# Taking the constant products off TensorE during the expert routing

### Which function is being tuned?

```python
def hier_moe(h, w_group, b_group, w_router, b_router, w_gate, w_up, w_down):
    lg = jnp.einsum('bsd,dg->bsg', h, w_group).astype(f32) + b_group.astype(f32)
    pg = jax.nn.softmax(lg, axis=-1)
    g_onehot = jax.nn.one_hot(jnp.argmax(lg, axis=-1), MOE_GROUPS, dtype=f32)
    pg_top = jnp.sum(pg * g_onehot, axis=-1)
    le = jnp.einsum('bsd,de->bse', h, w_router).astype(f32) + b_router.astype(f32)
    le = le.reshape(h.shape[0], h.shape[1], MOE_GROUPS, MOE_EXPERTS_PER_GROUP)
    le_g = jnp.einsum('bsge,bsg->bse', le, g_onehot)
    top_v, top_i = lax.top_k(le_g, MOE_TOPK)
    ...
    def per_seq(args):
        xs, gs = args
        a = jnp.einsum('sd,edf->sef', xs, w_gate)
        u = jnp.einsum('sd,edf->sef', xs, w_up)
        hid = jax.nn.silu(a) * u * gs[..., None].astype(xs.dtype)
        return jnp.einsum('sef,efd->sd', hid, w_down)
```

### What was edited?

`keep_busy` and its two calls per expert layer are taken out. Nothing else changes; no result depends on what they wrote.

```diff
-            def keep_busy(b, n):
-
-                for _ in range(n):
-                    mm(bank[b][:, :], ones, const[:, 0:512], start=True, stop=True)
-
...
                 g = G_MOE + layer
                 route_transposes(layer, 1)
                 route_products(layer, 1)
-                keep_busy((0, 7)[layer], 2)
                 pe.wait_ge(const_ready, 6)
...
                 mm(rank[:, 2 * NE:3 * NE], ones_b[:, :], hot_b[:, 1, :], start=False, stop=True).then_inc(rank_done, 1)
-                keep_busy((0, 7)[layer], 2)
```

### Where does the old version spend its time?

The page is one execution under the profiler, slowest core; times in us unless marked ns, Lnnn a source line. Parts: engine busy times, 40 slices in busy tenths (PEclk is TensorE's granted clock), DMA queues, the critical chain, the costliest instruction groups (busy, mean ns, idle before and its releaser), DMA issues.

```text
span 736.8 us, 12271 instructions
## 1 busy us (share of the span) xinstructions
PE 618.9 (84%) x5140; PEld 415.0 (56%) x5140; DVE 279.3 (38%) x661; ACT 200.5 (27%) x465; POOL 7.9 (1%) x13
## 2 busy tenths in 40 slices
PE   5999999999886585866999999988999868686583
PEld 5987888655553352433888866676655425243240
DVE  4575365722211202103937568764422220220104
ACT  5344453121110100103624269751211010010101
POOL 0000000000000000000001000000000000000000
PEclk8999999899998998999999999999999999798987
DMA  9969249999999999999999553025999999999992
GB/s 311 388 184 398 73 171 386 384 405 407 372 416 418 418 414 419 415 411 378 295 218 311 199 217 127 3 66 221 368 422 367 391 420 413 422 416 414 418 400 83
DMA packets 67459, 238.73 MB, mean 324 GB/s; under 512 B 14153, under 2 KB 18513, under 8 KB 51025
## 3 DMA queue, kind: packets, MB, share of 16 engines
q1 hardware_dynamic: 67408, 238.02, 84.4%
HBM read 236.96 MB, written 1.05 MB: 323 GB/s over the span
## 4 chain that ended last, share of the span: by engine, by line
PE 51%; issue 30%; DMA 14%; DVE 2%; ACT 1%; SPq 1%; DVEq 0%; POOLq 0%; POOL 0%; ACTq 0%
PE banks L1605 17%; DMA ring<-in_moe_w_gate 9%; PE banks L1833 7%; PE banks L1650 4%; DMA ring<-in_moe_w_up 3%; PE banks L1572 3%; PE banks L1783 2%; PE banks L2066 2%; PE banks L1876 1%; PE banks L1794 1%; PE banks L2084 1%; PE banks L1953 1%; PE banks L2102 1%; DMA ring<-in_mlstm_w_in 1%; PE banks L1581 1%
## 5 line engine op out<-in xcount | busy, mean ns | idle before, releaser
L1833 PE MATMUL banks<-ring,xT 128*32 128x256 f32 x1984 | 133.1, 419 | 45.1 <-DMA ring<-in_moe_w_gate 44.1
L1833 PEld LDWEIGHTS banks<-ring,xT 128*32 128x32 f32 x1984 | 72.8, 120 | 102.1 <-issue 66.6
L1180 DVE TENSOR_TENSOR xT<-banks,gains 128x512 f32<-128x512 f32 x16 | 11.1, 691 | 176.3 <-PE banks L1783 176.3
L1783 PEld LDWEIGHTS banks<-area,h 128*128 128x128 f32 x512 | 59.4, 192 | 8.8 <-issue 6.6
L775 ACT ACTIVATE xT<-banks,gains 128x128 f32<-128x128 f32 x64 | 18.2, 368 | 159.7 <-PE banks L1783 159.7
L1783 PE MATMUL banks<-area,h 128*128 128x128 f32 x512 | 60.1, 276 | 0.8 <-DVE area L1172 0.8
L1876 PE MATMUL banks<-ring,area 128*32 128x512 f32 x320 | 43.0, 685 | 19.1 <-DMA ring<-in_moe_w_down 17.1
L1605 PE MATMUL banks<-ring_r,xs_wide 128*128 128x512 f32 x144 | 57.4, 399 | 0.0
L1794 PE MATMUL banks<-area 128*128 128x512 f32 x112 | 51.8, 605 | 0.0
L451 DVE TENSOR_TENSOR ring_r<-ring,hi_A 128x1024 fp32r<-128x1024 f32 x32 | 38.8, 1222 | 29.6 <-ACT hi_A L445 29.6
L445 ACT ACTIVATE hi_A<-ring 128x1024 fp32r<-128x1024 f32 x32 | 33.7, 1056 | 40.0 <-PE banks L1605 22.5
(11 more groups left out here) (297 smaller groups left out, 985.4 us busy)
## 6 DMA issues: line engine op xcount, KB each, us to landing
ring<-in_moe_w_gate SPq DMA_DIRECT2D x32, 2048.0 KB, 18.2
ring<-in_moe_w_up SPq DMA_DIRECT2D x30, 2048.0 KB, 17.9
ring<-in_moe_w_down SPq DMA_DIRECT2D x24, 2048.0 KB, 20.5
ring<-in_mlstm_w_in SPq DMA_DIRECT2D x5, 2048.0 KB, 20.6
area<-in_moe_w_down SPq DMA_DIRECT2D x4, 2048.0 KB, 15.1
ring<-in_kv_w SPq DMA_DIRECT2D x3, 2048.0 KB, 19.8
ring<-in_mlstm_w_out SPq DMA_DIRECT2D x2, 2048.0 KB, 13.1
area<-in_moe_w_down SPq DMA_DIRECT2D x4, 1024.0 KB, 9.5
```

The source lines that it names most:

```text
L1180: dve.tensor_tensor(xwin[:, j % 2, KT // 2:KT, :], bank[6][:, :].rearrange("p (k n) -> p k n", k=KT // 2), gains[:, G_MOE + layer, KT // 2 ...
L1783: ins = mm(bank[5 + k // 4][:, k % 4 * P:(k % 4 + 1) * P], h[:, t, k, :], Sel[:, t, :], start=(t == 0), stop=(t == T - 1))
L1833: ins = mm(bank[4][r * WIN:(r + 1) * WIN, m * F:(m + 1) * F], xwin[:, j % 2, k, r * WIN:(r + 1) * WIN], w[r][:, k, :], start=(k == 0), sto ...
```

### How fast was the old version?

| what | value |
|---|---|
| time, median of 3 runs (lowest to highest) | 737.03 us (735.89 to 737.67) |
| profiled execution, its span | 738.64 us, 736.8 us |
| mean granted TensorE clock | 0.939 |
| busy: TensorE, weight loads, VectorE, ScalarE | 618.9, 415.0, 279.3, 200.5 us |
| constant products, first expert layer | 133.06 to 136.82 us and 136.85 to 139.68 us |
| constant products, second expert layer | 512.39 to 514.35 us and 516.08 to 518.04 us |
| selection matrix of the first quad written, per layer | 139.45 us; 518.74 us |
| DMA | 238.73 MB, 323 GB/s read and written over the span |

### Faster or slower?

Change in run time: +0.67%.

| | before | after |
|---|---|---|
| time, median (lowest to highest), 7 runs each | 736.03 us (733.89 to 738.72) | 741.48 us (739.35 to 743.99) |
| ratio after to before, 95% interval | | 1.0067 (1.0043 to 1.0091) |
| profiled execution, span | 738.64 us, 736.8 us | 741.93 us, 740.1 us |
| mean granted clock | 0.939 | 0.933 |
| busy: TensorE, weight loads | 618.9, 415.0 us | 613.7, 417.1 us |

The kernel became slower: by the ratio 4.9 us (0.0067 x 736), with an interval of 3.2 to 6.7 us; the two medians differ by 5.5 us. TensorE is busy for less time, yet the end is later.

A forecast was written before the change was run, and what follows sets the result against it. Transfers were taken to bound the layer from the first free ring slot. First layer -0.2 + 2.7 - 0.7 = +1.8 us, second +2.7 us, together +4.5 us, lowered to +3.6 us: 740.6 us, range 737.0 to 743.2 us.

The forecast's parts named there:

- the removed products had cost almost nothing: Expert layer start: the eight products stood almost wholly in TensorE's idle time; removing them frees at most about 0.2 us.
- the clock falls in the gaps: Around the seven rank products, both layers: TensorE idles some 3.3 and 2.7 us, and the granted clock is not held.
- the gather and the gate products behind it (the first to use the experts' weights) pay for it: After the idle time in each expert layer: the gather (3.8 us) and first gate products (3.7 us) lose 2.7 us.
- the second layer's loss reaches the end whole: Second expert layer: the first ring slot comes free late, transfers bound the layer from there, so all 2.7 us count.
- 0.7 us of the first layer's loss would be hidden in slack of the transfers: First expert layer: the gap in the transfers is shorter, so some 0.7 us of the loss may not show.
- the second layer might keep its clock: Second expert layer: the clock may hold or recover sooner, so the likeliest total is +3.6 us instead of +4.5 us.
- the two discounts: Deductions from the loss: 0.7 us hidden in the first layer, and +4.5 us lowered to +3.6 us for the second's clock.
- The other way: Both gaps: full clock throughout, or back during the first gather products; 736.9 us. Chance of within 0.2% was 0.20.
- One step: First expert layer before the change: clock fell to 0.50 ahead of the constants and recovered under them, mean 0.85 at 138-140 us.

### Why was the prediction right, and which of its terms were off?

The main cause of the measured outcome: without the constant products TensorE stands idle in each routing for 3.4 us ahead of the rank products (seven tiny ones that number the tokens of each expert) and for 2.5 us ahead of the gather (the products that collect the tokens of the first four experts). Its granted clock falls from 1.00 to 0.50 (2.4 to 1.2 GHz) in that time, and the gather behind it, whose start VectorE sets, takes 6.4 us instead of 3.8 us. The first slot of the ring of six buffers through which the weights come, freed by the gate products behind the gather, comes free 2.6 us later, and the transfers, which bound the rest of the layer, start again that much later. It happens in both expert layers, 5.1 us by the traces, and the time rose by the ratio 1.0067, 4.9 us of 736 us.

- That the removed products had cost almost nothing, 0.2 us in the first layer at most. Right, and a little more so than forecast. In both kernels 9.17 us pass in the second layer from the routing transposes to the gather. The 0.2 us credited to the first layer isn't there: in two other profiles with two products in each place there the gather waited 0.75 and 0.76 us for VectorE.
- That the clock falls in the gaps. Right, in both layers: 0.50 from 516 to 524 us in the second. The Trainium skill, page "TensorE: Matmul & The Clock Gate", section "Part 1: The HAM clock gate (the "warmup" mystery)", says that the throttled state is the default, that activity releases it, and names two states of the clock, 1.2 and 2.4 GHz. The trace agrees: a gather product takes 275 ns as the median and 582 ns as the longest in the kernel after, and a window's clock is 1.00 or 0.50, or a mean of both where it changes.
- That the gather and the gate products behind it (the first to use the experts' weights) pay for it, 2.7 us per layer. Right in size, and the gather paid all of it: 2.5 to 2.6 us of 6.35 and 6.44 us, with the gate products at 3.66 us as before.
- That the second layer's loss reaches the end whole. That it reaches the end is shown: with the products out in the second layer alone the time rose by 3.2 us (1.2 to 5.3). That all of it does is not: in five profiles with that layer's gate products 2.4 to 2.6 us late, the rest of the execution ended 1.2 to 2.3 us late against the 227.1 us of the two with the layer unchanged, counted from the routing transposes. Six products in place of two behind the ranks, in both layers, which delayed the gate products by 2.4 us each at a granted clock of 1.00, cost 5.4 us (3.5 to 7.3). So a late slot costs about its delay, whatever makes it late, and the clock matters through it.
- That 0.7 us of the first layer's loss would be hidden in slack of the transfers. Not seen. With the products out in the first layer alone the time from the routing transposes to the first gate product was 2.9 us longer and the time of the kernel rose by 3.8 us (2.4 to 5.2). In the five profiles with that stage 2.2 to 2.9 us longer the layer ended 2.2 to 3.4 us later than the 215.6 us of the other three. This term was mis-sized: its likeliest value is near zero.
- That the second layer might keep its clock, for which the sum of 4.5 us was cut to 3.6 us. It didn't: every profile with a gap left open there (the whole change, both gaps in the second layer only, and either gap alone) had the clock at 0.50 when the products behind the gap started. The uncut 2.7 us for each of two layers, 5.4 us, would have been near the 5.1 us of the traces.

So the time came out at 741.48 us, inside 737.0 to 743.2 us and 0.9 us above the forecast of 740.6 us. That the two are so close is in part luck: the forecast was counted from the 737.03 us of three runs, and seven runs put the kernel before at 736.03 us. The forecast rise was 3.6 us and the measured one 4.9 us by the ratio; the two discounts, 0.7 us and 0.9 us, cover the difference. The other way, in which the clock holds through both gaps, wasn't met (its time is 737.03 less 0.2, so 736.8 us and not the 736.9 us given), and halves of it neither: with only the gap ahead of the gather open the kernel lost 5.8 us, with only the gap ahead of the ranks open 6.3 us, as much as with both within their intervals.

One step rested on a chance. In the profile of the kernel before, the clock had already fallen to 0.50 ahead of the first layer's constants, and the prediction took this for the usual course. Of eight profiled kernels only that one and the one with the gap ahead of the ranks open had the first layer's routing products, which stand ahead of any gap, in 2.61 and 2.67 us; the other six had them in 1.97 or 1.98 us. The same page of the Trainium skill, in the same section, calls the warm-up of the clock run-variable. The profiles show the same of a fall: the clock was down by 132 us in two of them and not in six. Against the usual 12.95 us from the routing transposes to the first gate product the first layer lost 2.5 us, and not the 1.9 us that the two profiles alone show.

Open: with the six products in the second layer alone the kernel lost 5.4 us (3.5 to 7.4) where its gate products were 2.4 us late, and with only the gap ahead of the ranks open 6.3 us (4.1 to 8.4) for 3.8 us. The profiled executions of these two, 737.35 and 740.05 us, lie 2.4 and 3.9 us above the medians of the kernel before, as the traces give it, so the rest lies in executions without a trace. Single executions of the kernel before differ by more than that (732.8 to 738.4 us), so the agreement is weak. One source of such differences is seen: in the attention layer, from 351 to 353 us, the granted clock was 0.50 to 0.67 in three of eight profiles and 1.00 in five.

### What carries over to other kernels?

Ahead of deleting work whose result nobody reads, look at the granted clock behind it and at what the next products on TensorE hold up; here four products in each layer, which cost next to nothing, saved 2.5 to 2.6 us of it. Here both gaps had to be filled: with either of the two open, the loss in time was as large as with both, within the intervals. And ask which resource a late engine starves: 1.7 us lost one step later left the transfers full, while 2.4 to 2.6 us lost where the ring waited for its first free slot showed about one for one in the time.

### What did the runs show of the hardware that was not expected?

- With only the products ahead of the ranks kept, the clock fell inside a gap of 2.57 us in both layers (0.73 as a mean at 136 to 138 us, 0.81 at 518 to 520 us, then 0.50), though 1.96 us of products, a wait of 1.56 us and seven tiny products stood right ahead of the gap.
- Products issued after the clock had fallen did not spare the next work: two took 3.76 us instead of 1.96 us, and the gather behind them still took 4.48 and 4.60 us instead of 3.84 us.
- With six products behind the ranks, a fall of the clock in the first quad of the second layer made it 1.7 us longer from its transposes to the next gate products (6.49 us instead of 4.80 us) at a DMA share of 1.01, with no gap in the transfers.
